# Up products of two feed-forwards: high and low operand in one 512-column matmul, halves of the bank added on VectorE

## The chip, the cores and the metric

The kernel runs on one core of a Trainium2 chip. The metric is the device time of one execution in microseconds (us), as the median of several runs. The engines are TensorE (PE, with its weight loads as PEld), VectorE (DVE), ScalarE (ACT), GpSimd (POOL) and SyncE (SP), which here issues loads and stores.

## What is computed

Two transformer blocks work on 256 tokens of width 1024 in float32. The first block has a convolution and a differential attention, a cross attention, and a feed-forward that gathers rows of experts. The second block has two layers, a and b. Each ends in the feed-forward that the change touches:

```python
def sq_relu_mlp(x, w_up, w_down):        # w_up 1024 x 4096, w_down 4096 x 1024
    h = jax.nn.relu(x @ w_up)
    return (h * h) @ w_down
```

## The kernel before

**Products in three parts.** Every large product is made of a high part and a low part of each factor, both in float32r: `high` is a rounded copy, `low` is what remains. A product is high weight x high operand + low weight x high operand + high weight x low operand, added up in a PSUM bank.

**The stream of weights.** The weights come as 154 halves of 1 MB (128 partitions x 8 row blocks x 256 columns), in the order of `CHUNKS` (L65). SyncE loads half n into one of 3 raw slots once the low part of half n - 3 is made (L521). ScalarE makes the high part in one of 3 slots (`high_parts`, L613), when half n - 3 is multiplied. VectorE makes the low part in one of 2 slots (`low_parts`, L1535), when the high part is there and half n - 2 is multiplied. Each of these functions makes what is still missing up to a given half, so the order of the work on an engine is where its program calls them.

**Up product of a layer.** `mlp` of TensorE (L1407) calls `features` eight times, which is 16 halves. `half_chunk` (L1069) gives a half of 256 features one bank: for each of its two blocks of 128 features it runs 24 matmuls with a 128x128 weight tile as stationary and 256 tokens as moving operand (high x high 8 times, low x high 8 times, high x low 8 times; L1102), into one half of the bank. In the first halves of a layer, `normed` adds waits for the operand's tiles. Four banks serve such products in turn (`lin_bank`, L406); `plan` (L94) hands them out and `lin_bank_free` (L1064) makes TensorE wait until a bank is empty.

**What the others do meanwhile.** ScalarE's `mlp` (L957) makes high parts up to two halves ahead and waits for half j (`product`, L623), writes Relu of the bank to the tile `hidden` in SBUF (L962), frees the bank, squares in place (L965) and signals `hidden_ready`. VectorE's `mlp` (L2103) makes low parts for four halves (L2109), waits for the hidden tiles of these, and splits eight hidden tiles into high and low parts (`split`, L1588: a cast at L1591 and a subtraction at L1597) as operand of the down product. The first split, into operand buffer 1, falls into the up stage. The second waits until the up product is done, as buffer 0 holds the up product's operand.

**Down product.** 16 halves by `wide_half` (L1106): four banks of 128 tokens x 512 columns, operand as stationary, weights as moving operand in two runs of 256 columns (L1131).

Of the kernel before, what the change touches and what calls it, by code (L numbers as in the profile page):

```python
# [16 lines left out]
P = 128  # L17
# [38 lines left out]
for _name, _n in [("mix", 8), ("cross", 8), ("mem", 8), ("ffn", 8), ("mixa", 8), ("mixb", 8), ("mlpa", 8),  # L56
# [15 lines left out]

WIDE = ("v", "cv", "mixo", "co", "outa", "outb", "downa", "downb")

FIRST_CHUNK = {"mix": CHUNKS.index("q"), "mem": CHUNKS.index("ck"), "mem2": CHUNKS.index("mkva"),
               "cross": CHUNKS.index("cq"), "ffn": CHUNKS.index("pq"), "mixa": CHUNKS.index("ina"),
               "mlpa": CHUNKS.index("upa"), "mixb": CHUNKS.index("kvb"), "mlpb": CHUNKS.index("upb")}
# [16 lines left out]
def plan():  # L94

    lin, last, misc, early = {}, {}, {}, {}  # L100
    lin_uses, misc_uses = [0] * 4, [0] * 4

    def place(where, uses, key, bank=None):
        bank = len(where) % 4 if bank is None else bank
        where[key] = 4 * uses[bank] + bank
        uses[bank] += 1

    half = wide = 0
    seen = {}
    for n, c in enumerate(CHUNKS):  # L110
        i = seen.get(c, 0)
        seen[c] = i + 1
        if c in WIDE:
            half += 2
            i = i % 2 if c.startswith("down") else i
            if not c.startswith("down") or seen[c] > 6:
                wide += 1
                early[c, 2 * i] = wide
            for j in range(2):
                if (c, 2 * i + j) not in lin:  # L120
                    place(lin, lin_uses, (c, 2 * i + j))
                last[c, 2 * i + j] = half
            continue
        for j in range(2):
            half += 1
            key = (c, 2 * i + j)
            place(lin, lin_uses, key, len(lin) % 2 if c == "pq" else None)
            last[key] = half
        if c == "inb" and i:
            for p in range(SWA_TILES):  # L130
                place(lin, lin_uses, ("O", "swa", p))

    def m(*name):
        place(misc, misc_uses, name, len(misc) % 2 if name[0] == "sc" else None)

    def norm(n):
        for j in range(4):
            m("xT", n, j)

    def attention(kind, items, group, lag, between=(), fill=(), after=None, begun=False):  # L140
        for i in range(0 if begun else min(lag, items)):
            for g in range(group):
                m("S", kind, i * group + g)
        for key in between:
            m(*key)
        for i in range(items):
            if i + lag < items:
                for g in range(group):
                    m("S", kind, (i + lag) * group + g)
            elif after:  # L150
                m("S", after, i + lag - items)
            for name in fill[i] if i < len(fill) else ():
                m(*name)
            if i and kind != "swa":
                m("O", kind, i - 1)
            m("T", kind, i)
        if kind != "swa":
            m("O", kind, items - 1)

    norm("mix")  # L160
    m("bias")
    norm("mem")
    attention("diff", HEADS, 2, 1)
    m("subm")
    for j in range(4):
        m("sub", j)
    norm("mem2")
    for l in "ab":
        m("mkr", l)
    norm("cross")  # L170
    attention("cross", CROSS_HEADS, 1, 2)
    norm("ffn")
    for tb in range(TB):
        for j in range(4):
            m("sc", tb, j)
    norm("mixa")
    m("mqr", "a")
    attention("mema", MEM_HEADS, 1, 2, (), [(), [("pool", 0, 0), ("pool", 0, 1)], [("pool", 0, 2), ("pool", 1, 0)],
                                            [("pool", 1, 1), ("pool", 1, 2)]])
    norm("mlpa")  # L180
    norm("mixb")
    m("kr")
    for j in range(2):
        m("qr", j)
    attention("swa", SWA_HEADS, 1, 2, [("qr", 2)], [(), (), [("qr", 3)]], after="memb")
    attention("memb", MEM_HEADS, 1, 2, begun=True)
    norm("mlpb")
    return lin, last, misc, early


def build(nc, x_in, mem_in, mem2_in, wstream, experts, vecs_in, bc_in, final_g, rel_in, keys_in, pool_in,
# [3 lines left out]
    with ctx:  # L195
        def sb(name, shape, dt=F32):
            return ctx.enter_context(nc.sbuf_tensor(name, shape, dt))
# [10 lines left out]
        w_lo = sb("w_lo", [P, LO, KC, HW], F32R)  # L208
        x = sb("x", [P, TB, D])
        xn = sb("xn", [P, TB, D])  # L210
        op_hi = sb("op_hi", [P, 2, KC, S], F32R)
        op_lo = sb("op_lo", [P, 2, KC, S], F32R)
        memk = sb("memk", [P, 2, 2, S])
        memv = sb("memv", [P, 2, TB, S])
        vecs = sb("vecs", [P, NVEC])
# [205 lines left out]
        def empty_lin(ins, key):  # L421
            ins.then_inc(lin_free[LIN[key] % 4], 1)
# [181 lines left out]
        def _(act):  # L604
# [352 lines left out]
            def mlp(l):  # L957
                wt = "up" + l
                for j in range(16):
                    product((wt, j))  # L960
                    h = hidden[:, 2 * j:2 * j + 2, :]
                    empty_lin(act.activation(h, lin_bank((wt, j)).rearrange("p (a b) -> p a b", a=2), ACT.Relu),  # L962
                              (wt, j))
                    lin_emptied(act, (wt, j))
                    act.activation(h, h, ACT.Square).then_inc(hidden_ready, 1)  # L965


# [84 lines left out]
        def _(pe):  # L1052
# [53 lines left out]
            def wide_half(src, hi_made=None, lo_made=None, first=True, last=True):  # L1106

                n = state["half"]
                state["half"] += 1
                name = CHUNKS[n // 2]  # L1110
                i = CHUNKS[:n // 2].count(name)
                c, k0 = (i % 2 if name.startswith("down") else i), n % 2 * 4
                hi = w_hi[:, n % HI, :, :].rearrange("p (b a) c -> p b a c", b=2)
                lo = w_lo[:, n % LO, :, :].rearrange("p (b a) c -> p b a c", b=2)
                for tb in range(TB):
                    key = (name, 2 * c + tb)
                    if first and k0 == 0:
                        lin_bank_free(key)
                    if tb == 0:
                        pe.wait_ge(hi_ready, n + 1)  # L1120
                    for turn, (w, a) in enumerate(((hi, op_hi), (lo, op_hi), (hi, op_lo))):
                        if tb == 0 and turn == 1:
                            pe.wait_ge(lo_ready, n + 1)
                        for kc in range(4):
                            if tb == 0 and turn == 0 and hi_made:
                                hi_made(k0 + kc)
                            if tb == 0 and turn == 2 and lo_made:
                                lo_made(k0 + kc)
                            start = first and k0 == 0 and turn == 0 and kc == 0
                            stop = last and k0 == 4 and turn == 2 and kc == 3  # L1130
                            mm = pe.matmul(lin_bank(key), a[:, src, k0 + kc, tb * P:(tb + 1) * P], w[:, :, kc, :],  # L1131
                                           start=start, stop=stop, skip_group_check=True)
                    if tb == 0 and stop:
                        mm.then_inc(first_block_done, 1)
                mm.then_inc(half_done, 1)

# [268 lines left out]
                        turn_block(0, x[:, 0, :])[-1].then_inc(early_turned, 1)  # L1405

            def mlp(l, next_norm=None):  # L1407
                features(0, **normed("mlp" + l))
                for _ in range(7):
                    features(0)  # L1410

                for g in range(4):
                    k = dict(first=(g == 0), last=(g == 3))
                    if g == 3 and next_norm:
                        product_and_norm((g + 1) % 2, "down" + l, next_norm, **split_made(f"hidden{l}{g}"), **k)
                        continue
                    tokens((g + 1) % 2, **split_made(f"hidden{l}{g}"), **k)
                    tokens((g + 1) % 2, **k)
# [101 lines left out]
        def _(dve):  # L1520
# [582 lines left out]
            def mlp(l):  # L2103
                rs = add_and_take("out" + l, "mlp" + l, "mlp" + l, 0)

                do(dve.tensor_tensor(stats("mlp" + l)[1], rs, rs, ALU.mult))
                up_done = LAST[("up" + l, 15)]
                for g in range(4):
                    low_parts(LAST[("up" + l, 4 * g + 3)] + 1)  # L2109
                    dve.wait_ge(hidden_ready, 16 * "ab".index(l) + 4 * (g + 1))  # L2110

                    if g:
                        low_parts(up_done + (4 * (g - 1) if g > 1 else 0) + 2)
                        dve.wait_ge(half_done, up_done + (4 * (g - 1) if g > 1 else 0))
                    split(f"hidden{l}{g}", hidden[:, KC * g:KC * (g + 1), :], (g + 1) % 2)
                add_x("down" + l, stats("mlp" + l)[1])
# [135 lines left out]
```

## Time and profile before

| | us |
|---|---|
| median of 3 runs | 1745.73 |
| lowest, highest | 1743.44, 1746.11 |
| the profiled execution | 1741.14 |
| its span in the profile | 1739.3 |

The profile shows one execution. "Busy" is the time in which an engine had an instruction at work; TensorE's instructions overlap, so that the length of one is not the time between two. A row of a timeline or a chain starts with the start and the length in us; "x8" merges neighbours of a kind; in brackets stands the idle time before, and what ended it. In a group, "128x512 f32 x32 | 19.1, 598" means 32 instructions, 19.1 us busy in all, 598 ns mean.

### The profile page before, as it was taken

To read this page: it belongs to the slowest core of one execution; us is meant where nothing else is said; L and a number is where in the kernel's file an instruction comes from. 1 tells how busy PE (TensorE), PEld (TensorE's weight loads), DVE (VectorE), ACT (ScalarE), POOL (GpSimd) and SP (SyncE) were. 2 spreads that over 40 slices of the span, in tenths; PEclk is the share of its full clock that TensorE was granted. 3 is DMA by queue.
4 is the path that set the end of the run, shared out by engine and by line. 5 is a ranking of instruction groups with operands and counts; after the bars stand their busy time and mean duration, and the time that the engine had idled before them with its cause. 6 is when DMAs were issued, how large, how long until landed. Compare 5 with 4: busy or idle time off the path is not lost.

```text
span 1739.3 us, 20879 instructions
## 1 busy us (share of the span) xinstructions
PE 1513.3 (87%) x8008; PEld 1140.1 (66%) x8008; DVE 1061.5 (61%) x1937; ACT 752.8 (43%) x1394; POOL 275.1 (16%) x317
## 2 busy tenths in 40 slices
PE   7999999988997777777677777778999999889999
PEld 7998988977893332322232222238799879779987
DVE  5458646765496667666666676457544556754454
ACT  5544555444343333333343333235455346644532
POOL 0000000000014343333333334312000001100000
PEclk9999999999999999999999999999999999999999
DMA  6744444453469999999999999962345653124563
GB/s 247 245 176 152 150 146 146 170 170 122 145 269 415 420 421 422 421 421 421 421 413 421 421 416 419 416 263 75 123 179 185 193 193 127 49 98 175 189 193 121
DMA packets 71043, 442.11 MB, mean 254 GB/s; under 512 B 7031, under 2 KB 9343, under 8 KB 25504
## 3 DMA queue, kind: packets, MB, share of 16 engines
q0 software_dynamic: 36864, 268.45, 37.3%
q1 hardware_dynamic: 30208, 163.59, 27.3%
q10 hardware_dynamic: 3872, 8.75, 1.4%
q8 instruction: 63, 1.03, 0.2%
q14 instruction: 36, 0.29, 0.0%
HBM read 439.70 MB, written 2.63 MB: 254 GB/s over the span
## 4 chain that ended last, share of the span: by engine, by line
PE 59%; DMA 24%; DVE 9%; ACT 4%; issue 2%; POOL 0%; ACTq 0%; SPq 0%; DVEq 0%; PEldq 0%; POOLq 0%
PE banks L1102 29%; DMA arena<-experts,xn 24%; PE banks L1131 16%; PE banks L1396 7%; DVE arena L1947 2%; DVE w_lo L1542 2%; PE banks L1215 1%; PE banks L1168 1%; PE banks L1238 1%; ACT xn L904 1%; ACT xn L908 1%; ACT op_hi L645 1%; ACT w_hi L620 1%; ACT xn L897 1%; PE banks L1265 1%
## 5 line engine op out<-in xcount | busy, mean ns | idle before, releaser
L1396 PE MATMUL banks<-arena,xn 128*128 128x512 f32 x1024 | 479.3, 613 | 161.7 <-ACT xn L908 161.7
L1542 DVE TENSOR_TENSOR w_lo<-raw,w_hi 128x2048 fp32r<-128x2048 f32 x154 | 352.4, 2290 | 259.6 <-PE banks L1102 131.8
L1396 PEld LDWEIGHTS banks<-arena,xn 128*128 128x128 f32 x1024 | 187.7, 192 | 451.2 <-ACT xn L908 260.7
L1947 DVE CUSTOM_DVE_ANT_0 arena<-arena,banks 128x1024 f32<-128x1024 f32 x256 | 312.3, 1220 | 213.3 <-DMA arena<-experts,xn 213.0
L620 ACT ACTIVATE w_hi<-raw 128x2048 fp32r<-128x2048 f32 x154 | 293.3, 1911 | 160.3 <-PE banks L1131 130.0
L555 POOL DMA_INDIRECT arena<-experts,xn x256 | 243.4, 951 | 435.6 <-PE banks L1396 383.6
L1102 PE MATMUL banks<-op_hi,w_hi 128*128 128x256 f32 x1520 | 220.5, 287 | 2.3 <-ACT op_hi L645 2.3
L1102 PE MATMUL banks<-op_hi,w_lo 128*128 128x256 f32 x1520 | 214.7, 284 | 7.8 <-DVE w_lo L1542 7.8
L1102 PE MATMUL banks<-op_lo,w_hi 128*128 128x256 f32 x1520 | 214.2, 284 | 0.0
L897 ACT ACTIVATE xn<-xn,stat 128x2 f32<-128x2 f32 x128 | 37.8, 295 | 394.9 <-DVE xn L1947 394.9
L1102 PEld LDWEIGHTS banks<-op_hi,w_hi 128*128 128x128 f32 x1520 | 198.2, 193 | 7.0 <-ACT op_hi L645 4.3
L1102 PEld LDWEIGHTS banks<-op_hi,w_lo 128*128 128x128 f32 x1520 | 196.5, 192 | 9.2 <-DVE w_lo L1542 9.2
L1102 PEld LDWEIGHTS banks<-op_lo,w_hi 128*128 128x128 f32 x1520 | 196.9, 193 | 0.0
L542 POOL TENSOR_TENSOR stat<-stat,small 128x2 f32<-128x2 f32 (+1 forms) x12 | 7.9, 656 | 768.6 <-DVE stat L1560 746.1
L1131 PE MATMUL banks<-w_hi,op_hi 128*128 128x512 f32 x448 | 121.2, 392 | 6.4 <-ACT w_hi L620 3.3
L1131 PE MATMUL banks<-w_lo,op_hi 128*128 128x512 f32 x448 | 120.6, 391 | 0.0
L1131 PE MATMUL banks<-w_hi,op_lo 128*128 128x512 f32 x448 | 120.4, 391 | 0.0
L1131 PEld LDWEIGHTS banks<-w_hi,op_hi 128*128 128x128 f32 x448 | 83.1, 188 | 24.6 <-issue 8.0
L1131 PEld LDWEIGHTS banks<-w_lo,op_hi 128*128 128x128 f32 x448 | 84.6, 189 | 17.8
L1131 PEld LDWEIGHTS banks<-w_hi,op_lo 128*128 128x128 f32 x448 | 84.7, 189 | 17.8
L908 ACT ACTIVATE xn<-consts,xn 128x128 f32<-128x128 f32 x256 | 88.8, 394 | 4.2
L904 ACT ACTIVATE xn<-xn 128x1 f32<-128x1 f32 x256 | 61.4, 286 | 4.2
(235 smaller groups left out, 1141.5 us busy)
## 6 DMA issues: line engine op xcount, KB each, us to landing
raw<-wstream SPq DMA_DIRECT2D x154, 1024.0 KB, 5.0
arena<-experts,xn POOLq DMA_INDIRECT x256, 13.2
xn<-mem_in ACTq DMA_DIRECT2D x2, 1024.0 KB, 4.9
scratch<-scratch ACTq DMA_DIRECT2D x1, 1536.0 KB
x<-x_in SPq DMA_DIRECT2D x2, 512.0 KB, 4.4
arena<-scratch ACTq DMA_DIRECT2D x1, 1024.0 KB, 7.3
arena<-keys_in ACTq DMA_DIRECT2D x1, 1024.0 KB, 5.1
out_dram<-x SPq DMA_DIRECT2D x4, 256.0 KB, 2.0
```

The source lines that it names most:

```text
L555: pool.indirect_dma_start(rows[:, k % GSLOTS, :], None, experts, bass.IndirectOffsetOnAxis(ap=expert[:, k // PAIRS, at:at + 1], axis=0))\
L620: act.activation(w_hi[:, n % HI, :, :], raw[:, n % RAW, :, :], ACT.Copy).then_inc(hi_ready, 1)
L645: e = act.activation(op_hi[:, buf, t, :], misc_bank(("xT", n, j))[:, f * S:(f + 1) * S], ACT.Copy, scale=gain(gain_)[:, t:t + 1])
L897: act.activation(gact[:, s:s + 2], dots[:, s:s + 2], ACT.Gelu, scale=stats("ffn")[3][:, k // PAIRS:k // PAIRS + 1]).then_inc(gelu_ready, 1)
L904: act.activation(wact[:, s + e:s + e + 1], gact[:, s + e:s + e + 1], ACT.Copy, scale=weight[:, k // PAIRS, at:at + 1]).then_inc(wact_ready, 1)
L908: act.activation(diag[:, s + e, :], ident, ACT.Copy, scale=wact[:, s + e:s + e + 1])\
L1102: mm = pe.matmul(lin_bank(key)[:, tokens_], l, m, start=start, stop=stop, skip_group_check=not (first and last))
L1131: mm = pe.matmul(lin_bank(key), a[:, src, k0 + kc, tb * P:(tb + 1) * P], w[:, :, kc, :], start=start, stop=stop, skip_group_check=True)
L1168: mm = pe.matmul(b[:, f * S + tb * P:f * S + (tb + 1) * P], src[:, tb, at:at + P], root_diag[:, tb, :], start=True, stop=True, skip_group_ ...
L1396: mm = pe.matmul(sums[:, n, :], diag[:, s, :], rows[:, s, D + n * CW:D + (n + 1) * CW], start=(at == 0), stop=(at == PAIRS - 1), skip_grou ...
L1542: dve.tensor_tensor(w_lo[:, n % LO, :, :], raw[:, n % RAW, :, :], w_hi[:, n % HI, :, :].bitcast(F32), ALU.subtract).then_inc(lo_ready, 1)
L1947: dve.tensor_tensor_reduce(u, u, token_rows[k // PAIRS][:, :, :], 1.0, 0.0, ALU.mult, ALU.add, dots[:, s:s + 1]).then_inc(dot_ready, 1)
```

## The change

Both operand buffers become views of one tensor, so that the high and the low operand of a row block can be one moving operand of 2 x 256 columns. A block of 128 features now has a bank to itself, with the high operand's sums in the left half and the low operand's in the right. Its 24 matmuls become 8 of 512 columns with the high weights and 8 of 256 with the low weights (`paired_half`). In the first two halves of a layer, where the operand is still being made (`hi_made`), the first block keeps three passes of 256. `plan` places 32 banks for a layer's up product, where it placed 16. VectorE adds the two halves of each bank into `hidden` and frees it (`sums`), with the low parts made up to two halves ahead in front of each half's sums. ScalarE makes high parts up to two halves ahead, waits until both banks are emptied, and applies Relu and Square to `hidden` in place. The first split stands between the sums of halves 5 and 6.

```diff
+PAIRED = ("upa", "upb")
...
+        if c in PAIRED:
+            for j in range(2):
+                half += 1
+                wide += 1
+                for r in range(2):
+                    key = (c, 4 * i + 2 * j + r)
+                    place(lin, lin_uses, key)
+                    last[key] = half
+                early[c, 4 * i + 2 * j] = wide
             continue
...
-        op_hi = sb("op_hi", [P, 2, KC, S], F32R)
-        op_lo = sb("op_lo", [P, 2, KC, S], F32R)
+        op = sb("op", [P, 2, 2, KC, S], F32R)
+        op_hi, op_lo = op[:, 0], op[:, 1]
...
                 for j in range(16):
-                    product((wt, j))
+                    high_parts(LAST[(wt, 2 * j)] + 2)
                     h = hidden[:, 2 * j:2 * j + 2, :]
-                    empty_lin(act.activation(h, lin_bank((wt, j)).rearrange("p (a b) -> p a b", a=2), ACT.Relu),
-                              (wt, j))
-                    lin_emptied(act, (wt, j))
+                    lin_emptied(act, (wt, 2 * j))
+                    lin_emptied(act, (wt, 2 * j + 1))
+                    chain(act, act.activation(h, h, ACT.Relu), act_chain)
                     act.activation(h, h, ACT.Square).then_inc(hidden_ready, 1)
...
+            def paired_half(src, hi_made=None, lo_made=None):
...
+                for r in range(2):
+                    key = (name, at + r)
+                    lin_bank_free(key)
+                    b, f = lin_bank(key), slice(r * P, (r + 1) * P)
+                    high, low = b[:, 0:S], b[:, S:2 * S]
+                    if r == 0:
+                        pe.wait_ge(hi_ready, n + 1)
+                    for kc in range(KC):
+                        if r == 0 and hi_made:
+                            hi_made(kc)
+                            pe.matmul(high, hi[:, kc, f], op_hi[:, src, kc, :], start=(kc == 0), stop=False,
+                                      skip_group_check=True)
+                        else:
+                            pe.matmul(b, hi[:, kc, f], op[:, :, src, kc, :], start=(kc == 0), stop=False,
+                                      skip_group_check=True)
+                    if r == 0:
+                        pe.wait_ge(lo_ready, n + 1)
+                    for kc in range(KC):
+                        mm = pe.matmul(high, lo[:, kc, f], op_hi[:, src, kc, :], start=False, stop=(kc == KC - 1),
+                                       skip_group_check=True)
+                    if r == 0 and lo_made:
+                        for kc in range(KC):
+                            lo_made(kc)
+                            mm = pe.matmul(low, hi[:, kc, f], op_lo[:, src, kc, :], start=(kc == 0),
+                                           stop=(kc == KC - 1), skip_group_check=True)
+                    if r == 0:
+                        mm.then_inc(first_block_done, 1)
+                mm.then_inc(half_done, 1)
...
-                features(0, **normed("mlp" + l))
-                for _ in range(7):
-                    features(0)
+                for _ in range(2):
+                    paired_half(0, **normed("mlp" + l))
+                for _ in range(14):
+                    paired_half(0)
...
-                up_done = LAST[("up" + l, 15)]
+                up_done = LAST[("up" + l, 31)]
+
+                def sums(js):
+
+                    for j in js:
+                        low_parts(LAST[("up" + l, 2 * j)] + 2)
+                        for key in (("up" + l, 2 * j), ("up" + l, 2 * j + 1)):
+                            wait_lin(dve, key)
+                            halves_ = lin_bank(key).rearrange("p (a b) -> p b a", a=2)
+                            empty_lin(dve.tensor_reduce(hidden[:, key[1], :], halves_, AX.X, ALU.add), key)
+
                 for g in range(4):
-                    low_parts(LAST[("up" + l, 4 * g + 3)] + 1)
+                    if g < 2:
+                        sums(range(6) if g == 0 else range(6, 16))
                     dve.wait_ge(hidden_ready, 16 * "ab".index(l) + 4 * (g + 1))
```

## Rows read from the trace of the kernel before

**Rows 1.** The page: busy time by engine; the chain that ended last, by line.

```profile
PE 1513.3 (87%) x8008; PEld 1140.1 (66%) x8008; DVE 1061.5 (61%) x1937; ACT 752.8 (43%) x1394; POOL 275.1 (16%) x317
...
PE banks L1102 29%; DMA arena<-experts,xn 24%; PE banks L1131 16%; PE banks L1396 7%; DVE arena L1947 2%; DVE w_lo L1542 2%; PE banks L1215 1%; PE banks L1168 1%; PE banks L1238 1%; ACT xn L904 1%; ACT xn L908 1%; ACT op_hi L645 1%; ACT w_hi L620 1%; ACT xn L897 1%; PE banks L1265 1%
```

**Rows 2.** Busy time by stage: the up stages of layers a and b.

```profile
core 0: us, PE busy (x) PEld busy (x) DVE busy (x) ACT busy (x) POOL busy (x), PEclk, DMA share, GB/s
1250.20:1344.10 93.90, 93.01 (x771) 92.40 (x770) 42.17 (x25) 49.47 (x52) 0.73 (x1) 1.00 0.52 184
...
1555.00:1648.90 93.90, 93.01 (x772) 92.39 (x770) 42.17 (x25) 49.48 (x52) 0.69 (x1) 1.00 0.53 185
```

**Rows 3.** The page's groups: matmuls by feature (L1102) and wide ones (L1131).

```profile
L1102 PE MATMUL banks<-op_hi,w_lo 128*128 128x256 f32 x1520 | 214.7, 284 | 7.8 <-DVE w_lo L1542 7.8
...
L1131 PE MATMUL banks<-w_hi,op_hi 128*128 128x512 f32 x448 | 121.2, 392 | 6.4 <-ACT w_hi L620 3.3
```

**Rows 4.** The chain in order of time (start, length): layer a, up then down.

```profile
1281.58 62.66 PE banks L1102 x520
1344.24 87.08 PE banks L1131 x384
```

**Rows 5.** Timeline of one up half in layer a, ScalarE and VectorE (start, length).

```profile
1257.20 0.60 ACT L962 ACTIVATE arena<-banks 128x512 f32<-128x512 f32 x1 [2.98 <-PE banks L1102]
1257.31 2.29 DVE L1542 TENSOR_TENSOR w_lo<-raw,w_hi 128x2048 fp32r<-128x2048 f32 x1 [0.51 <-PE banks L1102]
1257.83 0.64 ACT L965 ACTIVATE arena<-arena 128x512 f32<-128x512 f32 x1
...
1258.37 1.90 ACT L620 ACTIVATE w_hi<-raw 128x2048 fp32r<-128x2048 f32 x1
...
1262.96 0.60 ACT L962 ACTIVATE arena<-banks 128x512 f32<-128x512 f32 x1 [2.69 <-PE banks L1102]
```

**Rows 6.** Timeline at the end of layer a's output product: handovers between the two engines.

```profile
1244.26 3.73 ACT L620 ACTIVATE w_hi<-raw 128x2048 fp32r<-128x2048 f32 x2
...
1246.22 2.29 DVE L1542 TENSOR_TENSOR w_lo<-raw,w_hi 128x2048 fp32r<-128x2048 f32 x1 [1.25 <-ACT w_hi L620]
...
1248.42 1.28 DVE L1609 TENSOR_TENSOR x<-banks,x 128x512 f32<-128x512 f32 x2
...
1249.14 0.63 ACT L653 ACTIVATE arena<-x 128x512 f32<-128x512 f32 x1 [1.16 <-DVE x L1609]
```

**Rows 7.** Groups by form: ScalarE's Square on SBUF, and reductions on VectorE.

```profile
L965 ACT ACTIVATE arena<-arena 128x512 f32<-128x512 f32 x32 | 20.2, 632 | 1.0
...
L1924 DVE TENSOR_REDUCE arena<-arena 128x16 f32<-128x256 f32 x32 | 13.4, 418 | 0.6
...
L1650 DVE TENSOR_REDUCE nmax<-banks 128x2 f32<-128x512 f32 x12 | 8.2, 686 | 12.9 <-PE banks L1215 12.8
...
L1647 DVE TENSOR_REDUCE nmax<-arena 128x1 f32<-128x256 f32 x16 | 6.5, 409 | 0.0
...
L1647 DVE TENSOR_REDUCE nmax<-banks 128x1 f32<-128x256 f32 x12 | 5.0, 416 | 0.0
```

**Rows 8.** Timeline of layer a's first split, and TensorE's wait behind it.

```profile
1275.77 1.23 DVE L1591 CAST op_hi<-arena 128x2048 fp32r<-128x2048 f32 x1 [4.69 <-ACT arena L965]
...
1279.24 4.49 DVE L1542 TENSOR_TENSOR w_lo<-raw,w_hi 128x2048 fp32r<-128x2048 f32 x2
...
1281.58 1.22 PE L1102 MATMUL banks<-op_hi,w_lo 128*128 128x256 f32 x8 [0.42 <-DVE w_lo L1542]
```

**Rows 9.** Timeline of layer a: down products begin; the second split.

```profile
1344.08 1.09 PE L1131 MATMUL banks<-w_hi,op_hi 128*128 128x512 f32 x4
...
1346.56 1.22 DVE L1591 CAST op_hi<-arena 128x2048 fp32r<-128x2048 f32 x1
...
1350.02 2.29 DVE L1542 TENSOR_TENSOR w_lo<-raw,w_hi 128x2048 fp32r<-128x2048 f32 x1
```

**Rows 10.** The page: loads of the weight stream.

```profile
raw<-wstream SPq DMA_DIRECT2D x154, 1024.0 KB, 5.0
```

More of the change, by code:

```diff
@@ L122, in plan @@
                 last[c, 2 * i + j] = half
+            continue
+        if c in PAIRED:
[7 more added lines that the diff above has]
+                early[c, 4 * i + 2 * j] = wide
             continue
@@ L1133, in wide_half @@
                     if tb == 0 and stop:
+                        mm.then_inc(first_block_done, 1)
+                mm.then_inc(half_done, 1)
+            def paired_half(src, hi_made=None, lo_made=None):
+                n = state["half"]
+                state["half"] += 1
+                name = CHUNKS[n // 2]
+                at = 4 * CHUNKS[:n // 2].count(name) + 2 * (n % 2)
+                hi, lo = w_hi[:, n % HI, :, :], w_lo[:, n % LO, :, :]
+                for r in range(2):
[24 more added lines that the diff above has]
+                    if r == 0:
                         mm.then_inc(first_block_done, 1)
```

## The prediction

> **What bounds the kernel now.** I read the page first: TensorE is busy 87% of the span, and 29% of the chain that ended last is the by-feature products of L1102 [rows 1]. So time on TensorE in an up stage is time at the end, while VectorE and ScalarE have room. Next the table by stage: each up stage lasts 93.9 us, with TensorE at 93.0, VectorE at 42 and ScalarE at 49, the clock granted in full (2.4 GHz), and the DMA engines at 0.52 of their time [rows 2]. Nothing is scarce there but TensorE.
>
> Then the chain in order of time, for what a matmul really costs. In the groups of the page a matmul of 256 columns has a mean of 284 ns and one of 512 columns 392 ns [rows 3], and whoever subtracts these finds 176 ns for each pair made one. But these are lives of pipelined instructions. The chain shows the rate: 520 matmuls of 256 columns in 62.66 us, 120.5 ns each, and 384 of 512 columns in 87.08 us, 226.8 ns each [rows 4]. A half of 48 matmuls is 5.78 us, and ScalarE's Relus stand 5.76 apart in the timeline [rows 5].
>
> **What the change does to TensorE.** Per 128 features, the products of the high weights with the high and the low operand (8 + 8 matmuls of 256) become 8 of 512; the 8 with the low weights stay. A pair saves 2 x 120.5 - 226.8 = 14.2 ns. The first two halves of a layer keep their first block as it was, so 30 of 32 blocks have 8 pairs: 240 pairs, 3.4 us a layer, 6.8 us in all. A paired half is 16 x 226.8 + 16 x 120.5 = 5.56 us. The wide products of L1131 at 226.8 ns also move two runs of 256 columns, so I give the paired form the same rate. The Trainium skill, "TensorE: Matmul & The Clock Gate", section "Back-to-back issue gap", has a gap of N/2.4 + 2.5 ns, by which a pair would save 2.5 ns and all 480 of them 1.2 us; the trace has 14.2 ns.
>
> **What it does to the order of VectorE and ScalarE.** Here lies the cost. I number the up halves 0 to 15 and the down halves on from 16. Before, ScalarE did: high weights of half j+2, Relu of half j out of the bank, Square, high weights of j+3; its only wait was for TensorE. VectorE made the low weights when a slot came free, and no step of ScalarE waited for it. Now VectorE does: low weights of j+2, then the two sums of half j; ScalarE's Relu of j waits for these sums; its high weights of j+3 stand behind that Relu and Square in its queue; and VectorE's low weights of j+3 wait for those. Each half closes a ring in which one engine always waits for the other. The period of the ring is its steps added up, whatever TensorE does:
> - high weights ended to low weights begun, 0.05 us (the first of two ends 1.9 after 1244.26, the next engine starts at 1246.22) [rows 6];
> - low weights begun to the next VectorE instruction begun, 2.20 [rows 6];
> - two sums. No row shows a sum of halves. The nearest is a reduction of a bank of 128x512 at 686 ns; two additions from such banks took 1.28 us in a row, so I take 1.28 for two and 0.69 for the first [rows 6, 7];
> - sum ended to Relu begun, 0.04 [rows 6];
> - Relu, now on SBUF, like Square 0.63 and 0.03 to the next; Square begun to high weights begun 0.54; these 1.90 [rows 5, 7].
>
> Sum: 0.05 + 2.20 + 1.28 + 0.04 + 0.66 + 0.54 + 1.90 = **6.67 us against 5.56** that TensorE needs and 5.76 before.
>
> **From the ring to the end of the stage.** TensorE has two slots of low weights and four banks, of which a half now fills two (before, one). So half j+2 may not start before the first sum of half j, 0.05 + 2.20 + 0.69 + 0.05 = 2.99 us after the high weights of j+2. In layer a: the first low weights behind half 0 began at 1257.31 [rows 5]; with one block paired 0.11 earlier, 1257.20. The sums of 0 end at 1257.20 + 2.20 + 1.28 = 1260.68, and the high weights of half 3 at 1260.68 + 0.04 + 3.10 = 1263.82. Half 3 could start at 1266.8, when TensorE is still at half 2: the lead of the start is used up at half 5 (allowed at 1263.82 + 2 x 6.67 + 2.99 = 1280.15; TensorE, with halves of 5.67 and three of 5.56 behind 1257.1, is free at 1279.4). From there each half takes 6.67. The split of the first eight hidden tiles now stands between the sums of 5 and the low weights of 8. It takes 3.47 us [rows 8], beside ScalarE's 3.14 us of that turn, and so costs some 0.2. The high weights of the first down half end at 1263.82 + 13 x 6.67 + 0.2 = 1350.73; the down product starts 2.99 later, at 1353.72. In the trace of before it started at 1344.08 [rows 9]: **9.64 us later**, the 3.4 us of TensorE's gain swallowed.
>
> One thing is given on to the down stage. The sums of half 15 end at 1350.73 + 6.67 + 3.53 = 1360.93; the second split (begun 0.1 before that, as neighbours overlap) and the low weights of half 18 follow, 3.46 + 2.29 [rows 9], to 1366.6. TensorE wants them at 1353.72 + 2 x 5.44 + 0.91 = 1365.5: 1.1 us of stall. Then VectorE has caught up, as before. A layer loses 10.7 us, two layers (layer b shows the same stage [rows 2]) **21.5 us**.
>
> At nothing I cost: the one tensor for both operands (same bytes); the loads, which wait for the low weights three halves back and land in 5.0 us [rows 10], within two periods, where TensorE would otherwise wait; the sums' time in itself, since VectorE idles more than half of the stage: it is the order, not the load, that costs. GpSimd has one instruction in the stage, 0.73 us [rows 2], ahead of the sums and untouched. The stall of 0.42 us behind the first split [rows 8] goes; the ring is late in its place.
>
> The profiled execution took 1741.14 us (span 1739.3); with 21.5 that is 1762.6. The median of the runs shown, 1745.73, lies 4.6 above it, and I forecast from that: 1745.7 + 21.5 = **1767.2 us**.
>
> **Bounds of the unknown price.** The sum enters the ring twice a half, so a layer's delay moves by 14 times the change of the two sums, and some more. Low end: a reduction of a 128x256 bank at 416 ns [rows 7], two in 0.78: the ring is 6.17, a layer loses 2.5 + 0.3, the kernel is at 1751. High end: 16 outputs cost a reduction of 256 elements 418 ns where one output costs 409 [rows 7], 0.6 ns an output; 256 outputs add 0.15 us, two sums take 1.59, the ring is 6.98, a layer loses 14.3 + 1.5: 1777. I take 686 ns, as that row reads as many elements from the same kind of bank. That a sum costs nothing, or less, is excluded: it reads 512 elements. The Trainium skill, "VectorE: DVE Perf Modes", section "The perf-mode tier table", lets a reduction run in the single-rate form alone, an estimate of 512 / 0.96 = 533 ns at the clock that the page gives, by which the loss would be some 11.5 us, inside the cheaper rival below; the trace's 686 ns for such a bank is more.
>
> **Rivals.**
> - The ring stays hidden and TensorE's gain comes through: 1745.7 - 6.8 = 1738.9, faster. It decides if the ring is shorter than 5.56 us, that is if both sums took under 0.2 us, or if ScalarE's high weights did not stand behind the Relu. For it speaks that both engines are under 55% busy [rows 2]; against it the code's order and every duration. 0.05. Half hidden, within 0.2%: 0.03. By the gap that the Trainium skill has on its page "TensorE: Matmul & The Clock Gate" ("Back-to-back issue gap"), the hidden ring would leave 1744.5, no change that can be told.
> - Cheaper sums, 1751 to 1762: for it, that other operations on half as many elements take 0.42; against it, that none on 512 does. 0.14.
> - Dearer sums (256 outputs, operands 1 KB apart), 1773 to 1780: no row has such a pattern. 0.14.
> - The ring as worked out, 1762 to 1773: 0.64.
>
> **The numbers.** A measurement of this kernel tells 0.2% (3.5 us) from no change. Slower by more than that: 0.64 + 0.14 + 0.14 = 0.92; the same 0.03; faster 0.05. The range takes both ends of the sum's price, 1751 to 1778, and leaves out the faster and the equal cases and the far end of the dear ones.
>
> **What would show it.** In the changed profile: paired matmuls of 512 columns at 227 ns in unbroken runs; Relus 6.7 us apart instead of 5.76; ScalarE's Relu waiting for VectorE's sum, VectorE's low weights for ScalarE's high ones, both for most of 30 halves; TensorE idle some 1.1 us before most halves from the sixth on, released by the sums; down products starting 9 to 10 us later against half 0. I am wrong if TensorE runs through the stage without gaps, if the sums measure far from 0.69, or if ScalarE is seen making high weights while VectorE makes low ones.

## The result and the profile after

| | before | after |
|---|---|---|
| median, us | 1745.83 (4 runs, 1743.44 to 1746.11) | 1768.06 (4 runs, 1767.65 to 1770.86) |
| the profiled execution, span | 1741.14, 1739.3 | 1768.07, 1766.3 |

By the medians the changed kernel is slower by 22.2 us. The ratio over the runs is 1.0139, with a 95% interval of 1.0123 to 1.0155, which stands for 21 to 27 us. The forecast was 1767.2.

The page of the changed kernel, busy time by engine and the chain that ended last by line, against [rows 1]:

```profile
PE 1524.9 (86%) x7528; PEld 1121.6 (63%) x7528; DVE 1099.7 (62%) x2001; ACT 753.4 (43%) x1394; POOL 276.0 (16%) x317
...
DMA arena<-experts,xn 24%; PE banks L1114 18%; PE banks L1143 15%; PE banks L1444 8%; DVE w_lo L1591 6%; ACT w_hi L632 4%; DVE arena L2165 2%; DVE arena L1996 2%; PE banks L1263 1%; PE banks L1216 1%; ACT arena L976 1%; ACT xn L916 1%; PE banks L1286 1%; ACT xn L920 1%; ACT op L657 1%
```

TensorE's 480 fewer matmuls don't show as time saved. Among the chain's lines the paired products (L1169) don't even appear; VectorE's low weights (L1591) and sums (L2165) do. The table by stage, from a layer's first up matmul to its first down matmul, against [rows 2]:

```profile
core 0: us, PE busy (x) PEld busy (x) DVE busy (x) ACT busy (x) POOL busy (x), PEclk, DMA share, GB/s
...
1252.54:1356.72 104.18, 93.27 (x531) 80.25 (x529) 59.60 (x55) 46.94 (x49) 0.73 (x1) 1.00 0.47 161
...
1570.35:1674.52 104.17, 93.27 (x531) 80.23 (x529) 59.60 (x55) 46.94 (x49) 0.70 (x1) 1.00 0.47 161
```

Each up stage takes 104.2 us where it took 93.9. TensorE is busy 93.27 of these: 11 us of gaps a layer. VectorE is busy 17 us longer than before, with the sums, and is still idle for 44.6 us. To see what the idle engines wait for, one turn of the ring in layer a's timeline, from one pair of sums to the next, against [rows 5]:

```profile
1281.95 1.28 DVE L2165 TENSOR_REDUCE arena<-banks 128x256 f32<-128x512 f32 x2
...
1283.33 0.63 ACT L976 ACTIVATE arena<-arena 128x512 f32<-128x512 f32 x1 [3.62 <-DVE arena L2165]
1283.99 0.63 ACT L977 ACTIVATE arena<-arena 128x512 f32<-128x512 f32 x1
...
1284.53 1.90 ACT L632 ACTIVATE w_hi<-raw 128x2048 fp32r<-128x2048 f32 x1
...
1286.46 2.29 DVE L1591 TENSOR_TENSOR w_lo<-raw,w_hi 128x2048 fp32r<-128x2048 f32 x1 [3.23 <-ACT w_hi L632]
...
1288.67 1.28 DVE L2165 TENSOR_REDUCE arena<-banks 128x256 f32<-128x512 f32 x2
...
1290.05 0.63 ACT L976 ACTIVATE arena<-arena 128x512 f32<-128x512 f32 x1 [3.62 <-DVE arena L2165]
```

Read it as a relay: the sums end at 1283.23, then come Relu and Square, the high weights from 1284.53, the low weights from 1286.46, and the next sums from 1288.67. Each step starts when the one before it ends, to within 0.1 us. From Relu to Relu it is 6.72 us, and so on for the stage but for the turn with the first split. The waits in total (who waited for whom, us, times, longest):

```profile
ACT arena L976 <- DVE arena L2165: 122.0, 32, 6.6
...
DVE w_lo L1591 <- ACT w_hi L632: 105.7, 39, 3.5
...
PEld banks L1169 <- DVE arena L2165: 23.6, 22, 1.2
```

Every one of 32 Relus waited for the sums. The low weights waited for the high weights 105.7 us in all, against 14.9 before. TensorE's part, in its timeline (the row of 1256.49 is the first paired block; in brackets the idle time before and its releaser):

```profile
1256.49 2.00 PE L1169 MATMUL banks<-op,w_hi 128*128 128x512 f32 x8
...
1282.69 2.11 PE L1169 MATMUL banks<-op,w_hi 128*128 128x512 f32 x8 [0.82 <-DVE arena L2165]
...
1289.41 2.11 PE L1169 MATMUL banks<-op,w_hi 128*128 128x512 f32 x8 [0.86 <-DVE arena L2165]
...
1356.72 1.19 PE L1143 MATMUL banks<-w_hi,op 128*128 128x512 f32 x4 [0.87 <-DVE arena L2165]
...
1369.70 1.20 PE L1143 MATMUL banks<-w_lo,op 128*128 128x512 f32 x4 [0.90 <-DVE w_lo L1591]
```

From the sixth half on, TensorE waits 0.8 to 1.0 us a half for a bank that the sums empty; the row of 1356.72 is the first down product, and that of 1369.70 the wait of 0.90 us for the low weights of half 18. Before, the same stretch, from the second block of half 0 to the down product, ran from 1254.12 to 1344.08: 89.96 us; now it is 100.23, in both layers. 10.27 + 0.90 us, twice, is 22.3 us, against 22.2 between the medians. The two profiled executions differ by 4.7 us more than that: 2.4 lie ahead of layer a's up stage, 1.8 between its down product and layer b's up stage, and 0.5 at the end. In the first two of these stretches the granted clock was 0.98, where it was 0.99 before; before's profiled execution was also the shortest of its runs.

### The profile page after: what moved, and what is told of

Its sections match the earlier page's. It is cut to its first block, busy times and chain, and to the rows that moved or that the text cites. A ratio compares the mean times of both kernels' runs of the same rounds, so it can differ in the third digit from the quotient of the medians.

```text
span 1766.3 us, 20017 instructions
## 1 busy us (share of the span) xinstructions
PE 1524.9 (86%) x7528; PEld 1121.6 (63%) x7528; DVE 1099.7 (62%) x2001; ACT 753.4 (43%) x1394; POOL 276.0 (16%) x317
## 4 chain that ended last, share of the span: by engine, by line
PE 48%; DMA 24%; DVE 16%; ACT 8%; issue 4%; POOL 0%; ACTq 0%; SPq 0%; DVEq 0%; POOLq 0%
DMA arena<-experts,xn 24%; PE banks L1114 18%; PE banks L1143 15%; PE banks L1444 8%; DVE w_lo L1591 6%; ACT w_hi L632 4%; DVE arena L2165 2%; DVE arena L1996 2%; PE banks L1263 1%; PE banks L1216 1%; ACT arena L976 1%; ACT xn L916 1%; PE banks L1286 1%; ACT xn L920 1%; ACT op L657 1%
## 5 line engine op out<-in xcount | busy, mean ns | idle before, releaser
L1591 DVE TENSOR_TENSOR w_lo<-raw,w_hi 128x2048 fp32r<-128x2048 f32 x154 | 352.4, 2290 | 255.5 <-ACT w_hi L632 105.7
L1114 PE MATMUL banks<-op,w_hi 128*128 128x256 f32 x2016 | 273.3, 286 | 1.4 <-ACT op L657 1.4
L1114 PEld LDWEIGHTS banks<-op,w_hi 128*128 128x128 f32 x2016 | 255.3, 193 | 5.2 <-ACT op L657 2.6
L1143 PE MATMUL banks<-w_hi,op 128*128 128x512 f32 x896 | 226.8, 393 | 8.1 <-ACT w_hi L632 3.3
L1143 PEld LDWEIGHTS banks<-w_hi,op 128*128 128x128 f32 x896 | 168.7, 189 | 44.9 <-issue 8.0
L1114 PE MATMUL banks<-op,w_lo 128*128 128x256 f32 x1008 | 142.6, 284 | 7.5 <-DVE w_lo L1591 7.5
L1169 PE MATMUL banks<-op,w_hi 128*128 128x512 f32 x480 | 122.7, 397 | 19.2 <-DVE arena L2165 19.2
L1114 PEld LDWEIGHTS banks<-op,w_lo 128*128 128x128 f32 x1008 | 130.4, 192 | 8.5 <-DVE w_lo L1591 8.5
L1143 PE MATMUL banks<-w_lo,op 128*128 128x512 f32 x448 | 121.6, 394 | 1.8 <-DVE w_lo L1591 1.8
L1169 PEld LDWEIGHTS banks<-op,w_hi 128*128 128x128 f32 x480 | 86.0, 188 | 39.2 <-DVE arena L2165 23.6
L1143 PEld LDWEIGHTS banks<-w_lo,op 128*128 128x128 f32 x448 | 84.6, 189 | 20.4 <-DVE w_lo L1591 2.6
L1174 PEld LDWEIGHTS banks<-op,w_lo 128*128 128x128 f32 x512 | 69.5, 190 | 4.8
L976 ACT ACTIVATE arena<-arena 128x512 f32<-128x512 f32 x32 | 20.2, 632 | 122.0 <-DVE arena L2165 122.0
L1174 PE MATMUL banks<-op,w_lo 128*128 128x256 f32 x512 | 71.2, 282 | 0.0
```

What stands on the lines that cost most here:

```text
L976: chain(act, act.activation(h, h, ACT.Relu), act_chain)
L1114: mm = pe.matmul(lin_bank(key)[:, tokens_], l, m, start=start, stop=stop, skip_group_check=not (first and last))
L1169: pe.matmul(b, hi[:, kc, f], op[:, :, src, kc, :], start=(kc == 0), stop=False, skip_group_check=True)
L1174: mm = pe.matmul(high, lo[:, kc, f], op_hi[:, src, kc, :], start=False, stop=(kc == KC - 1), skip_group_check=True)
L1591: dve.tensor_tensor(w_lo[:, n % LO, :, :], raw[:, n % RAW, :, :], w_hi[:, n % HI, :, :].bitcast(F32), ALU.subtract).then_inc(lo_ready, 1)
```

## Experiments

All but one of the nine kernels start from the changed one; e4, e6 and e8 have e1's edit besides their own. The ratio is to the kernel before, run beside each, with its 95% interval. "Stretch" is the time from layer a's first paired block (or its place) to its first down matmul, in the trace.

| kernel | ratio | interval | stretch, us |
|---|---|---|---|
| before | 1 | | 89.96 |
| changed | 1.0139 | 1.0123 to 1.0155 | 100.23 |
| e1, high weights ahead | 0.9972 | 0.9958 to 0.9985 | 86.68 |
| e2, sums first | 0.9964 | 0.9948 to 0.9979 | 86.68 |
| e3, unpaired | 1.0133 | 1.0111 to 1.0154 | 100.32 |
| e4, unpaired, high weights ahead | 0.9985 | 0.9973 to 0.9997 | 89.28 |
| e5, Relu twice | 1.0252 | 1.0233 to 1.0272 | 109.41 |
| e6, Relu twice, high weights ahead | 0.9965 | 0.9953 to 0.9977 | 86.68 |
| e7, sums twice | 1.0413 | 1.0394 to 1.0431 | 121.23 |
| e8, sums twice, high weights ahead | 0.9980 | 0.9970 to 0.9989 | 87.88 |
| e9, sums first, operand in one run | 0.9968 | 0.9955 to 0.9980 | 86.68 |

The theory is the ring: the order of the work in two engines' queues sets the time of the stage. The rivals: the added work costs by itself (VectorE's load, reading banks beside TensorE), or the banks do, since a half now fills two of four.

### e1: the ring cut on ScalarE

```diff
-                    high_parts(LAST[(wt, 2 * j)] + 2)
+                    high_parts(LAST[(wt, 2 * j)] + 3)
```

> ScalarE makes the high weights of half j+3 ahead of its wait for the sums of half j; all else as changed. Ring theory: the ring is cut, both engines' work falls beside TensorE, Relus stand 5.6 us apart, and TensorE has no gap behind the start. The kernel takes 1745.8 less the gain of 60 paired blocks (2.88 - 2.79 us each in the two traces, 5.2 us) less the two stalls of 0.42: about 1740. Rival (load: the sums on VectorE and the Relus on SBUF cost by their own time or by reading banks beside TensorE, whatever the order): stays at 1768. Rival (banks: a half fills two of four banks, so TensorE waits for emptied banks anyway): between, above 1750.

It took 1739.74 us, against 1743.88 for the kernel before beside it. The timeline, ScalarE and VectorE over two halves:

```profile
1265.77 1.93 ACT L632 ACTIVATE w_hi<-raw 128x2048 fp32r<-128x2048 f32 x1 [0.75 <-PE banks L1174]
1265.78 2.29 DVE L1591 TENSOR_TENSOR w_lo<-raw,w_hi 128x2048 fp32r<-128x2048 f32 x1 [2.15 <-PE banks L1174]
...
1267.99 1.28 DVE L2165 TENSOR_REDUCE arena<-banks 128x256 f32<-128x512 f32 x2
...
1269.36 0.63 ACT L976 ACTIVATE arena<-arena 128x512 f32<-128x512 f32 x1 [1.67 <-DVE arena L2165]
...
1271.35 1.92 ACT L632 ACTIVATE w_hi<-raw 128x2048 fp32r<-128x2048 f32 x1 [0.69 <-PE banks L1174]
...
1274.95 0.63 ACT L976 ACTIVATE arena<-arena 128x512 f32<-128x512 f32 x1 [1.67 <-DVE arena L2165]
```

High weights and low weights now run side by side (1265.77 and 1265.78), both released by TensorE, and Relus stand 5.59 us apart. TensorE's row of the table by stage, from the first up matmul:

```profile
1253.09:1343.72 90.63, 90.17 (x531) 79.70 (x530) 60.13 (x55) 51.66 (x52) 0.73 (x1) 1.00 0.55 190
```

It is busy 90.17 of 90.63 us, with VectorE at 60, as in the changed kernel (59.6). In the stretch of 86.68 us itself its timeline shows no wait. The instructions and the banks are the same and one number of the order is changed, so neither the load nor the banks make the loss.

### e2: the ring cut on VectorE

```diff
-                        low_parts(LAST[("up" + l, 2 * j)] + 2)
                         for key in (("up" + l, 2 * j), ("up" + l, 2 * j + 1)):
...
                             empty_lin(dve.tensor_reduce(hidden[:, key[1], :], halves_, AX.X, ALU.add), key)
+                        low_parts(LAST[("up" + l, 2 * j)] + 2)
```

> VectorE adds the halves of half j first and makes the low weights of half j+2 behind them; ScalarE's order as changed. Ring theory: the sums no longer wait for the high weights of j+2, so the same ring is cut at another place: again about 1740, Relus 5.6 us apart. Load or banks: 1750 to 1768, as in the other order.

It took 1737.98 us. Here ScalarE's order is the changed kernel's, and it is VectorE that lets it go:

```profile
1264.07 0.69 DVE L2164 TENSOR_REDUCE arena<-banks 128x256 f32<-128x512 f32 x1 [1.86 <-PE banks L1174]
1264.68 2.28 DVE L1591 TENSOR_TENSOR w_lo<-raw,w_hi 128x2048 fp32r<-128x2048 f32 x1
1264.85 0.64 ACT L976 ACTIVATE arena<-arena 128x512 f32<-128x512 f32 x1 [2.24 <-DVE arena L2164]
...
1266.06 1.90 ACT L632 ACTIVATE w_hi<-raw 128x2048 fp32r<-128x2048 f32 x1
...
1270.44 0.63 ACT L976 ACTIVATE arena<-arena 128x512 f32<-128x512 f32 x1 [2.48 <-DVE arena L2164]
```

The sum of the second bank starts when TensorE has filled it, and Relu, Square and the first half of the high weights run beside the low weights. The stretch is e1's to the hundredth. Two cuts at different places remove the same 13.55 us a layer.

### e3 and e4: the pairing undone, with and without the ring

```diff
-                            pe.matmul(b, hi[:, kc, f], op[:, :, src, kc, :], start=(kc == 0), stop=False,
+                            pe.matmul(high, hi[:, kc, f], op_hi[:, src, kc, :], start=(kc == 0), stop=False,
+                                      skip_group_check=True)
+                            pe.matmul(low, hi[:, kc, f], op_lo[:, src, kc, :], start=False, stop=False,
                                       skip_group_check=True)
```

> Each matmul of 512 columns is made two of 256 again (high operand into the left half of the bank, low operand into the right); banks, sums and order as changed. Ring theory: TensorE needs 5.76 us a half, still under the ring's 6.72, so its gain was hidden and taking it away costs nothing: 1768, within 1.5 of the changed kernel. If TensorE sets the time of the stage anywhere: up to 5 us more, 1773.

> Both edits: matmuls of 256 again, and the high weights of half j+3 ahead of the wait. Ring theory: TensorE sets the stage at 5.76 us a half, about 1745, as the kernel before less the two stalls of 0.42; the distance to the same order with paired matmuls, about 5 us, is what the pairing is worth (14.2 ns a pair by the prediction would be 6.8; two gaps of N/2.4 + 2.5 ns would be 1.2).

e3 took 1768.22 us, as long as the changed kernel, though it gives up TensorE's gain. Its timeline:

```profile
1292.70 0.39 PE L1169 MATMUL banks<-op,w_hi 128*128 128x256 f32 x1 [0.70 <-DVE arena L2167]
...
1293.33 0.63 ACT L976 ACTIVATE arena<-arena 128x512 f32<-128x512 f32 x1 [3.62 <-DVE arena L2167]
...
1299.41 0.39 PE L1169 MATMUL banks<-op,w_hi 128*128 128x256 f32 x1 [0.70 <-DVE arena L2167]
```

Its halves are 6.71 us apart, the changed kernel's turn, and TensorE only waits less ahead of each, 0.70 where it was 0.86. So the pairing was worth nothing in the ring's order. e4 took 1741.84 us. The ratios of e4 and e1, 0.0013 apart, can't resolve the pairing; the stretches can. Their first and last rows, e4 and then e1:

```profile
1256.07 0.28 PE L1169 MATMUL banks<-op,w_hi 128*128 128x256 f32 x1
...
1345.35 1.09 PE L1143 MATMUL banks<-w_hi,op 128*128 128x512 f32 x4
```

```profile
1257.04 2.00 PE L1169 MATMUL banks<-op,w_hi 128*128 128x512 f32 x8
...
1343.72 1.09 PE L1143 MATMUL banks<-w_hi,op 128*128 128x512 f32 x4
```

The pairing is worth 89.28 - 86.68 = 2.60 us a layer, 5.2 in all. e4's stretch is 0.68 shorter than that of the kernel before. That is the stall of [rows 8]: the bracket there shows 0.42, but from start to start of the matmuls around it 0.68 is lost.

### e5 and e6: more work for ScalarE

```diff
                     chain(act, act.activation(h, h, ACT.Relu), act_chain)
+                    chain(act, act.activation(h, h, ACT.Relu), act_chain)
```

> The changed kernel with ScalarE's Relu done twice in place. Ring theory: 0.66 us more in the ring (6.72 to 7.38), 14 times a layer, and as much again in the wait for the low weights of half 18: 10 us a layer, 1768 + 20 = 1788. Rival (load of VectorE, of the banks or of TensorE): ScalarE has over 3 us free in each half, so nothing: 1768.

> The same second Relu, with the high weights of half j+3 ahead of the wait. Ring theory: without the ring the second Relu lies beside TensorE (ScalarE 3.8 of 5.59 us a half): as without it, 1739 to 1741. If work of ScalarE on hidden costs by itself: 20 us more, 1760.

e5 took 1787.83 us, 19.8 above the changed kernel. One turn of ScalarE:

```profile
1262.46 0.63 ACT L976 ACTIVATE arena<-arena 128x512 f32<-128x512 f32 x1 [6.58 <-DVE arena L2166]
1263.13 0.63 ACT L977 ACTIVATE arena<-arena 128x512 f32<-128x512 f32 x1
1263.79 0.63 ACT L978 ACTIVATE arena<-arena 128x512 f32<-128x512 f32 x1
1264.33 1.90 ACT L632 ACTIVATE w_hi<-raw 128x2048 fp32r<-128x2048 f32 x1
1269.85 0.63 ACT L976 ACTIVATE arena<-arena 128x512 f32<-128x512 f32 x1 [3.62 <-DVE arena L2166]
```

The turn is 7.39 us: the 0.66 of the second Relu enters in full, on an engine that is idle about half of the time. In e6 the same Relu costs nothing (1737.85 us), and the first Relus of two halves stand 5.59 apart:

```profile
1277.64 0.63 ACT L976 ACTIVATE arena<-arena 128x512 f32<-128x512 f32 x1 [1.67 <-DVE arena L2166]
...
1283.23 0.63 ACT L976 ACTIVATE arena<-arena 128x512 f32<-128x512 f32 x1 [1.67 <-DVE arena L2166]
```

### e7 and e8: more work for VectorE

```diff
+                            do(dve.tensor_reduce(hidden[:, key[1], :], halves_, AX.X, ALU.add))
                             empty_lin(dve.tensor_reduce(hidden[:, key[1], :], halves_, AX.X, ALU.add), key)
```

> The changed kernel with each sum of halves done twice, the first waited for. Ring theory: two sums of 0.69 and two handovers more, 1.4 us, in the ring (6.72 to 8.1), 14 times a layer, some 2.5 us more at its ends: 22 us a layer, 1768 + 45 = 1813. Rival (load of VectorE: 22 us more of work a layer in a stage of 104, of which it is busy 64): little or nothing, under 1775.

> The same second sums, with the high weights of half j+3 ahead of the wait. Ring theory: VectorE needs 5.0 of 5.59 us a half, so the sums stay beside TensorE but for the half with the first split (3.5 us more), where TensorE waits about 1 us a layer: 1740 to 1743. If a sum costs by itself, by its time or its reading of banks: 1760 or more.

e7 took 1816.22 us, with Relus 8.17 us apart:

```profile
1264.98 0.63 ACT L976 ACTIVATE arena<-arena 128x512 f32<-128x512 f32 x1 [8.03 <-DVE arena L2166]
...
1273.15 0.63 ACT L976 ACTIVATE arena<-arena 128x512 f32<-128x512 f32 x1 [5.07 <-DVE arena L2166]
```

e8 took 1740.09 us, although VectorE is busy 78.94 of the 88.77 us from 1256.00 to the down product by the table of stages. TensorE waits once, behind the first split, as the expectation had it:

```profile
1299.96 2.11 PE L1169 MATMUL banks<-op,w_hi 128*128 128x512 f32 x8 [0.93 <-DVE arena L2166]
```

The second sums are 44 us of work on VectorE (1143.8 us busy on the page of either kernel, 1099.7 on that of the changed one). They cost 48 us in the ring's order and some 2 in the other.

### e9: the operand in one run

```diff
-        op = sb("op", [P, 2, 2, KC, S], F32R)
-        op_hi, op_lo = op[:, 0], op[:, 1]
+        op = sb("op", [P, 2, KC, 2, S], F32R)
+        op_hi, op_lo = op[:, :, :, 0], op[:, :, :, 1]
...
-                            pe.matmul(b, hi[:, kc, f], op[:, :, src, kc, :], start=(kc == 0), stop=False,
+                            pe.matmul(b, hi[:, kc, f], op[:, src, kc], start=(kc == 0), stop=False,
```

It starts from e2.

> Sums first (which cut the ring), and the operand tensor laid out so that high and low of a row block are neighbours: the 512 moving columns are one run, where they were two runs of 256 that lie 16 KB apart. In the changed kernel eight paired matmuls take 1.84 us (230 ns each) where the wide ones take 226.8, whose runs lie 4 KB apart. If the distance of the runs costs these 3 ns, eight take 1.81 us, a stage is 0.9 us shorter, and the kernel within 2 us of that with sums first alone (0.9964 of the kernel before), too little for the clock but plain in the trace. If it is the change between matmuls of 512 and 256 columns, the trace shows 1.84 again. If VectorE's and ScalarE's writes in runs cost more, the splits (3.47 us) grow and the time with them.

It took 1739.43 us, ratio 0.9968 where e2 had 0.9964. Eight paired matmuls, start to the next start, take 1.84 us as before:

```profile
1264.53 2.00 PE L1169 MATMUL banks<-op,w_hi 128*128 128x512 f32 x8
1266.37 1.12 PE L1174 MATMUL banks<-op,w_lo 128*128 128x256 f32 x8
```

So the distance of the two runs is not what makes a paired matmul 230 ns where the wide one has 226.8. The change between matmuls of 512 and 256 columns is what remains of the two causes named; it was not tried by itself.

## Why the prediction was right

The time (1768.06 for 1767.2) and the mechanism came as forecast; several terms were off in size, too little to show in the time. That the forecast came within 1 us is in part luck, as the interval of the loss reaches from 21 to 27 us. Of the signs, the Relus and the two waits came as said; the down product started 10.27 us later, just past the 9 to 10 forecast, and TensorE's idle time before a half is 0.86 in the brackets where 1.1 was forecast (from start to start it is 6.72 - 5.59 = 1.13).

**The view.** It took the price of a matmul from the chain's rate and not from the mean of the group. The means would have said 176 ns a pair, 84 us for 480; the runs say 5.2 us (e4 against e1). The groups of the changed kernel show the same mismatch, 397 ns for what comes every 230:

```profile
L1169 PE MATMUL banks<-op,w_hi 128*128 128x512 f32 x480 | 122.7, 397 | 19.2 <-DVE arena L2165 19.2
...
L2165 DVE TENSOR_REDUCE arena<-banks 128x256 f32<-128x512 f32 x64 | 41.0, 682 | 0.0
...
L976 ACT ACTIVATE arena<-arena 128x512 f32<-128x512 f32 x32 | 20.2, 632 | 122.0 <-DVE arena L2165 122.0
```

**The ring.** Forecast 6.67 us, measured 6.72. The steps in the turn shown above are 0.66 and 0.54 for Relu and Square, 1.93 for the high weights and their handover, 2.21 for the low weights, 1.28 for the sums, and 0.10 from the sums to Relu. The 0.05 that the forecast lacked lies in this last handover, put at 0.04. The chain in order of time has it (start, length; ACTq is ScalarE's sequencer):

```profile
1281.95 1.29 DVE arena L2165 x2
1283.24 0.02 issue
1283.27 0.02 ACTq L440
1283.28 0.04 issue
1283.33 0.64 ACT arena L976
```

Between the sums and the Relu stands a wait instruction of ScalarE's queue (L440): the program waits for two banks there, one after the other, where [rows 6] had one wait. That this second wait costs the 0.06 is read from the chain; no run took it out. Over 13 turns the 0.05 makes up the 0.63 us by which a layer's down product starts later than forecast (10.27 against 9.64).

**The unknown price.** The sum was put at the 686 ns of a reduction with two outputs; with 256 outputs it is 682 (L2165 above). Both bounds, 416 and 840, were far off the mark. The estimate of 533 ns that the prediction worked out from the Trainium skill ("VectorE: DVE Perf Modes", "The perf-mode tier table") counts 512 elements at one a cycle and nothing else; the measured 682 is above it, and the measurement decides. e7 shows what hung on it: 0.69 us more a sum costs 24 us a layer.

**The parts beside it.** The first split cost 0.14 of the 0.2 given (6.86 us from Relu to Relu there). The stall in the down stage was 0.90 for 1.1. TensorE's gain was mis-sized: a block takes 2.79 us instead of 2.88, and by the 2.60 us of e4 against e1 for 240 pairs a pair saves 10.8 ns, not 14.2. One nanosecond lies in the rate of its two matmuls of 256 columns: the timeline has 8 in 0.96 us, 120.0 each, where the chain had 120.5, as its piece in [rows 4] begins with the slower group behind the stall and runs to the end of its last matmul (1344.24) and not to the next start (1344.08). Some 3 lie in the paired matmul, 230 for 226.8; these rates come to 10.0 a pair, and the hundredths in which the rows are given allow for the 0.8 between. The error didn't touch the forecast, since the ring hid the gain, as e3 shows. The Trainium skill ("TensorE: Matmul & The Clock Gate", "Back-to-back issue gap") gives N/2.4 + 2.5 ns as the gap of a matmul by itself. The 2.5 ns a pair that the prediction took from it are further from 10.8 than its 14.2.

**The rivals.** "The ring stays hidden" failed where it was said to decide: the ring is longer than TensorE's half, and the high weights do stand behind the Relu. e1 lifts that condition, and a gain comes: forecast 6.8 us, by the stretches 2 x 3.28 = 6.6, by the ratio 2.6 to 7.3. That 6.6 is near 6.8 is luck: 5.2 of it is the pairing, which the rival put at 6.8, and 1.4 are the two stalls, which it left out.

## What to carry to other kernels

Before work is handed from one engine to another, write down both queues in order and look for a ring: A's step waits for B's, which stands behind a step that waits for A's. Its period is the sum of its steps, however idle the engines are, as e5 and e7 show by what one more step costs. It has to be compared with the time that the busiest engine needs for the same turn. Where it is longer, make one engine do its next independent step ahead of the wait: here one number turned a loss of 1.4% into a gain of 0.3%.

## What the runs showed of the hardware

A reduction of a bank's 512 elements on VectorE takes 682 ns into 256 outputs, with the two operands of each 1 KB apart, and 686 ns into two outputs. A matmul of 256 columns with its own weight load comes every 120.0 ns, one of 512 every 226.8 among its like and every 230 between groups of 256; whether the two runs of its operand are neighbours or 16 KB apart makes no difference.
